# The load and split of the last gate's weights, placed ahead of the down weights of expert 30

### What does this kernel compute?

```python
x = x + jnp.matmul(merged, w_out)
x = x + hier_moe(rms_norm(x, g_ffn), w_grp, b_grp, w_rt, b_rt, w_gate, w_up, w_down)
gate = jax.nn.sigmoid(jnp.matmul(rms_norm(x, g_ple), w_ple_gate))   # 1024 x 1024
x = x + gate * jnp.matmul(p_i, w_ple_proj)
...
return rms_norm(x, g_final)
```

### What does the change do?

The four gate halves are loaded ahead of the down halves of expert 30, instead of behind those of expert 31. All four are loaded in the same loop as the expert weights, none between the loads of the pair rows. All four splits stand behind `weigh(30)` on ScalarE and behind `y_lo` of expert 30 on VectorE, each ahead of that engine's work for down of expert 31. Before, one stood in expert 31 and three in the tail. The slots of all four, and of their high parts, are now taken from those that were used earlier, and the last four down halves take slots that were used later.

```diff
--- before.py
+++ after.py
@@ -253,8 +253,9 @@
     for h in EXPERT_HALVES:
         if h == ("gate", PROJ_E + 2, 0):
             order += [("p", 0, 0), ("ple_proj", 0, 0)]
+        if h == ("down", NE - 2, 0):
+            order += [("ple_gate", n, i) for n, i in PLE_GATE]
         order.append(h)
-    order += [("ple_gate", n, i) for n, i in PLE_GATE]
     queue = collections.deque((k, 0) for k in range(SLOTS))
     place, high, used, count, last = {}, {}, 0, [0] * SLOTS, False
 
@@ -649,7 +650,7 @@
                              by_rows(w_ple_gate[0])[:, 4 * h:4 * h + 4, 512 * e:512 * e + 512]).then_inc(slot_loaded[k], 16)
             else:
                 sp.dma_start(slot[k][:], half_source(what, e, h)).then_inc(slot_loaded[k], 16)
-        for n, h in enumerate(LOADS[:-2]):
+        for n, h in enumerate(LOADS):
             load_slot(n, *h)
         sp.wait_ge(over_list, 2)
         n_over = sp.value_load(over[0:1, 16:17], min_val=0, max_val=NOVER)
@@ -669,9 +670,6 @@
         for b in range(2):
             sp.wait_ge(scattered[b], 16 * NE // 2)
         for t in range(NT):
-            if t == 2:
-                for n in range(len(LOADS) - 2, len(LOADS)):
-                    load_slot(n, *LOADS[n])
             sp.wait_ge(half_used, PAIR_FREE[t])
             sp.dma_start(pair_in[t].rearrange("p k d -> p (k d)"),
                          pairs_d[t * 2 * P:(t + 1) * 2 * P].rearrange("(p k) d -> p (k d)", k=2)).then_inc(x_in[t], 16)
@@ -1386,9 +1384,10 @@
                 silu(e + 1)
             if e % 2 and e + 3 < NE:
                 copy_rows(e // 2 + 2)
-            if e == NE - 1:
-                gate_split_high(0)
             weigh(e)
+            if e == NE - 2:
+                for m in range(len(PLE_GATE)):
+                    gate_split_high(m)
             if e == PROJ_E:
                 project()
         act.wait_ge(over_list, 2)
@@ -1444,10 +1443,7 @@
             act.wait_ge(tail_squared, t + 2)
             act.activation(stat[:, 4 + t:6 + t], stat[:, t:t + 2], ACT.Sqrt, scale=1.0 / D, bias=eps[:, 0:1]).then_inc(tail_rms, 1)
 
-        gate_split_high(1)
         tail_copy(0)
-        gate_split_high(2)
-        gate_split_high(3)
         tail_square(0)
         tail_square(1)
         tail_roots(0)
@@ -1873,12 +1869,13 @@
                 dve.tensor_copy(to_token[:, e - (NE - 3)], bank[0]).then_inc(xt_done, 1)
             if e == NE - 3:
                 pick_last(1)
-            if e == NE - 1:
-                gate_split_low(0)
             if e >= NE - 2:
                 dve.wait_ge(y_done, e + 1)
                 dve.scalar_tensor_tensor(out=y_lo[:, e % 2], in0=bank[5 + e % 2], scalar=slot_weight[:, e:e + 1],
                                          in1=y_hi[:, e % 2].bitcast(F32), op0=ALU.mult, op1=ALU.subtract).then_inc(y_low, 1)
+            if e == NE - 2:
+                for m in range(len(PLE_GATE)):
+                    gate_split_low(m)
             if e in (3, 5, 7, 9):
                 overflow_part((e - 3) // 2)
             if e == PROJ_E + 2:
@@ -1955,12 +1952,9 @@
         add_pairs(0)
         add_last(0)
         tail_lows(0)
-        gate_split_low(1)
         add_pairs(1)
         add_last(1)
-        gate_split_low(2)
         tail_inverse(0)
-        gate_split_low(3)
         for t in range(NT):
             add_gated(t, 0)
             if t + 1 < NT:
```

### Where does the old version spend its time?

How to read it: one execution, slowest core, us unless ns; L and a number is a source line. 1 busy time by engine, 2 the same in 40 slices (tenths; PEclk the granted TensorE clock), 3 DMA queues, 4 the chain that set the end, 5 groups by cost and what they waited for, 6 DMA issues and landing times.

```text
span 1030.3 us, 11949 instructions
## 1 busy us (share of the span) xinstructions
PE 973.2 (94%) x4770; PEld 595.3 (58%) x4770; DVE 382.6 (37%) x778; ACT 309.4 (30%) x530; POOL 144.7 (14%) x141
## 2 busy tenths in 40 slices
PE   5999999999999999998999999999999999999696
PEld 4776787576688888885434444444333344443474
DVE  4225697655453536336121111111101111032875
ACT  5334424746432214241111111111111111212564
POOL 0202123836600000000000100000000000010300
PEclk8999999999999999998999999999999999999799
DMA  8422131000072250855899999999999999999501
GB/s 308 151 82 82 41 97 33 1 2 1 2 281 87 87 196 3 326 207 194 333 422 419 421 420 420 421 420 420 421 421 420 420 420 417 419 421 412 206 21 62
DMA packets 58376, 256.04 MB, mean 249 GB/s; under 512 B 12094, under 2 KB 12734, under 8 KB 33232
## 3 DMA queue, kind: packets, MB, share of 16 engines
q1 hardware_dynamic: 49456, 248.26, 60.2%
q0 software_dynamic: 2560, 4.20, 1.1%
q10 hardware_dynamic: 6304, 2.80, 1.0%
HBM read 248.95 MB, written 10.49 MB: 252 GB/s over the span
## 4 chain that ended last, share of the span: by engine, by line
PE 74%; DMA 15%; DVE 5%; ACT 2%; POOL 2%; issue 1%; SPq 0%; ACTq 0%; DVEq 0%; POOLq 0%
PE psum L701 36%; PE psum L1035 17%; DMA slot<-in_w_up 13%; PE psum L992 4%; PE psum L1054 4%; PE psum L1053 3%; PE psum L1071 1%; PE psum L1011 1%; PE psum L886 1%; PE psum L871 1%; DMA pair_in<-pair_rows 1%; PE psum L1001 1%; PE psum L859 1%; PE psum L847 1%; DVE ple_gate_lo L1830 1%
## 5 line engine op out<-in xcount | busy, mean ns | idle before, releaser
L1035 PE MATMUL psum<-slot,xt 128*64 128x512 f32 x512 | 238.8, 611 | 14.7 <-DMA slot<-in_w_up 12.4
L1036 PE MATMUL psum<-slot,xt 128*64 128x512 f32 x512 | 239.1, 611 | 0.0
L1035 PEld LDWEIGHTS psum<-slot,xt 128*64 128x64 f32 x512 | 67.1, 139 | 142.0 <-issue 136.5
L701 PE MATMUL psum<-w_hi,act_hi 128*128 128x512 f32 x288 | 115.5, 401 | 6.1 <-DVE w_lo L556 6.1
L2026 POOL DMA_INDIRECT pair_rows<-y,slot_pair x30 | 31.2, 1041 | 627.5 <-ACT y L1369 627.5
L1053 PE MATMUL psum<-slot,ht 128*64 128x512 f32 x256 | 115.8, 595 | 1.2 <-DVE ht L1856 1.2
L1054 PE MATMUL psum<-slot,ht 128*64 128x512 f32 x256 | 115.9, 596 | 0.0
L701 PE MATMUL psum<-w_lo,act_hi 128*128 128x512 f32 x288 | 113.1, 393 | 0.0
L701 PE MATMUL psum<-w_hi,act_lo 128*128 128x512 f32 x288 | 112.7, 391 | 0.0
L556 DVE TENSOR_TENSOR w_lo<-raw,w_hi 128x2048 fp32r<-128x2048 f32 (+1 forms) x31 | 70.5, 2275 | 84.1 <-ACT w_hi L551 84.0
L1362 ACT ACTIVATE small<-psum,slot_inv 64x512 f32<-64x512 f32 x32 | 21.9, 684 | 256.3 <-PE psum L1036 255.2
(11 more groups left out here) (278 smaller groups left out, 1476.6 us busy)
## 6 DMA issues: line engine op xcount, KB each, us to landing
slot<-in_w_gate SPq DMA_DIRECT2D x64, 1024.0 KB, 23.4
slot<-in_w_up SPq DMA_DIRECT2D x64, 1024.0 KB, 24.6
slot<-in_w_down SPq DMA_DIRECT2D x64, 1024.0 KB, 24.0
raw<-in_w_in SPq DMA_DIRECT2D x22, 1024.0 KB, 5.1
raw<-in_w_out SPq DMA_DIRECT2D x4, 1024.0 KB, 5.1
slot<-in_w_ple_gate SPq DMA_DIRECT2D x4, 1024.0 KB, 20.0
pair_in<-pair_rows SPq DMA_DIRECT2D x4, 1024.0 KB, 14.5
rows_tok<-in_x SPq DMA_DIRECT2D x4, 512.0 KB, 6.9
```

What stands on the lines that cost most here:

```text
L701: mms = [pe.matmul(ps, a, b, start=first and n == 0, stop=last and n == 2) for n, (a, b) in enumerate(ops)]
L1035: mm_g = pe.matmul(ps[FIRST:2 * FIRST, :], left, g[:, k, :], start=first, stop=last)
L1036: mm_u = pe.matmul(ps[0:FIRST, :], left, u[:, k, :], start=first, stop=last)
```

### What were the times without the change?

| | before |
|---|---|
| median of 3 runs | 1030.96 us |
| profiled execution: time | 1032.11 us |
| profiled execution: span of the core | 1030.3 us |
| TensorE matmul busy | 973.2 us (94%) |
| VectorE busy | 382.6 us (37%) |
| ScalarE busy | 309.4 us (30%) |
| GpSimd busy | 144.7 us (14%) |
| moved by DMA, mean rate | 256.04 MB, 249 GB/s |
| mean granted clock of TensorE | 0.981 of full |

### What did the forecast say?

Loads were taken to set the pace in the last experts, with splits then delaying the copy of `ht`. The gate's product 25 us later, less 3.2 and about 1 us, gave net 21 us; forecast 1050 us, range 1038 to 1056 us.

### Faster or slower?

Slower: a run takes 1.9% more time than it did.

The changed kernel takes 1050.26 us (median of 4 runs, 1050.03 to 1052.14), the kernel before 1030.74 us (4 runs, 1030.13 to 1032.24). The ratio is 1.019, with a 95% interval of 1.0166 to 1.0214: slower by 19.5 us.

The account below looks back on a forecast made before the run.

Parts of the forecast that it names:

- The sum: Tail from expert 30's down: gate's product 25 us later, minus 3.2 us of waits and about 1 us of gaps, net 21 us.
- 5 to 8 us of the loss would go: Low splits and TensorE's clock: 5 to 8 us less loss if the sums overlap the splits less or the clock stays full.
- The loads set the pace, and four of them ahead put the down weights back by 10 us.: Load queue, last experts: 2.5 us per half, four ahead make 10 us; expert 30's second down half lands near 952 us.
- Down of 30 ends near 954 us.: TensorE, expert 30: down ends near 954 us, its results are drained by 957, and only then do the splits start.
- The low splits take 11 us of their own and 8 us from the pair sums.: VectorE before the copy of `ht`: splits from about 957.6 us take 11 + 8 us, ending at 977 us.
- Down of 31 runs at half clock and takes 7 us.: TensorE, expert 31: after idling at 0.51 of its clock, down takes near 7 us instead of 3.5, until 984 us.
- Drain, low part, additions and transposes take 6 us more.: Between down of 31 and the gate: 6 us more, so the gate's product begins near 990 instead of 964.8 us.
- The splits must be done before the copy of `ht`, so the wait for it is the loss.: VectorE, expert 31: splits stand ahead of the copy of `ht` that down needs, ending at 977 us while TensorE idles.
- Some 4 us come back in the tail.: Tail: the 3.2 us that TensorE waited for splits come back, and about 1 us of other gaps.
- The strongest way to the other side: Down halves ready 10 us before use, splits fitting in: some 1028 us; chance of faster by over 0.2% was 0.04.

### Why was the prediction right?

1050 us was forecast and 1050.26 us measured. The main cause is VectorE's block of low splits. Before, one low split ran ahead of the gate's product and three beside it, where they cost TensorE 3.2 us of waiting. The change puts all four, 19.05 us of VectorE, on the path that leads to that product. With the four loads moved and the splits left in their old places the kernel took 1036.8 us, so the block's place makes 13.4 of the 19.5 us, and the place of the loads the other 6: later down weights, and one low split that takes 9.02 instead of 2.74 us as it falls beside the pair sums.

The steps are right in kind, but that the number hits within 0.3 us is luck. The sum gave a loss of 21 us, which is 1052 us; the forecast was set 2 us lower, as 5 to 8 us of the loss would go if the sums overlapped the splits less or the clock stayed full. Neither happened: all four sums fell beside the splits, and the clock fell to half. Measured were 19.5 us between the medians and 21.2 us between the profiles (from one and the same load to the end, as the changed kernel's profile is 3.3 us ahead at that load).

- **The loads set the pace, and four of them ahead put the down weights back by 10 us.** Right. The second down half of expert 30 was forecast for 952 us; with TensorE kept busy by spare products, which shows its landing by itself, it came at 952.25 us, in a profile within 0.4 us of that of the kernel before at the first load that waits for a used half. TensorE waited 7.3 us for the first one. The 10 us themselves weren't measured, as no profile shows when these halves landed before.
- **Down of 30 ends near 954 us.** Too early. The half clock was counted for expert 31 only, but the first wait also brought it on: down of 30 took 6.65 us (947.14 to 953.79) instead of some 3.5. Its end at 953.8 us looks right only because the profiled execution was 3.3 us ahead by then; on the clock of the profile before it ended at 957.1 us.
- **The low splits take 11 us of their own and 8 us from the pair sums.** Right: 19.05 us, and 10.69 us with the sums held until the splits were done, which brought the kernel to 1045.2 us. The Trainium skill's page "SBUF — State Buffer", section "SBUF: two separate sides", says that a VectorE instruction with two inputs in SBUF, as the low split has, and a GpSimd instruction that reads SBUF take a common pair of ports by an exclusive lock, held for a whole instruction. The trace agrees: a VectorE instruction of 0.74 us takes 2.83 us beside a sum of some 2.8 us, four times for four sums.
- **Down of 31 runs at half clock and takes 7 us.** Nearly: the granted clock was 0.50 behind the wait, but came back after five of the eight pairs of products, and the whole took 5.70 us, 1.3 us less than forecast. With TensorE kept busy it took 3.7 us, and the kernel 1048.5 us.
- **Drain, low part, additions and transposes take 6 us more.** They took 7.0 us (982.1 to 989.07).
- **The splits must be done before the copy of `ht`, so the wait for it is the loss.** The wait was there, 21.4 us. But as a cause it was put one step too early. With the splits behind all outputs of expert 31 the wait for `ht` was gone, and the kernel still took 1048.5 us, 16.3 us over the kernel before on that chip, as TensorE then waited 16.2 us for the first addition of pair rows. The sum was right, since it counted VectorE's time and not TensorE's idle time.
- **Some 4 us come back in the tail.** Too small by about 2 us. The gate's first product came 27.6 us later (24.3 in the profiles, and 3.3 by which one ran ahead), and TensorE's last one 21.2 us later, so 6.4 us came back: the 3.2 us of waits for low splits, 2.4 us because the gate's first twelve products now start 0.23 us apart instead of 0.43, and 0.8 us that aren't accounted for. The granted clock at these products was 0.50 before and 1.00 after the change. Before, TensorE had stood idle for 3.5 us shortly ahead of them, now for no more than 1.6 us at a time. This error and the one on down of 30 (3.1 us) point in opposite directions and nearly cancel, which is luck too.
- **The strongest way to the other side**, down weights ready long before use, didn't occur: TensorE waited for them.

### What carries over to other kernels?

Work that is ready early isn't free early. Where engines run in program order, a block of side work costs whatever stands behind it on its own engine, and a place beside another engine's long work can hide it, even where a wait of some us remains. Before moving such a block, add up what its engine must still do for the next critical step, and see which other engine's work falls beside it. And don't take the longest wait as the cause: move the block past it and see whether the wait comes back elsewhere, as it did here (21.4 us for `ht`, then 16.2 us for `x_after`).

### What did the runs show of the hardware?

A pause of 2 us on TensorE ahead of the first product of expert 0 was followed by half the clock in some executions (that product took 0.98 to 1.12 us in five profiles) and by the full clock in others (0.64 us in two). With the same code there, the issue of the first load behind it came at 479.98 and 480.17 us in two profiles, and between 482.62 and 483.29 us in five. Single executions can therefore differ by some 3 us for this alone. The kernel before ran from 1027.49 to 1035.39 us in one set of seven; what else widens that spread isn't shown. A difference of 3 us between two profiles is to be looked for ahead of the change first.
